# Moving the border between the sample's keys and its values five prompt items forward

### Which function is being tuned?

```python
q_a, kv_cmp, kv_sel, kv_win, g_a, qkv_b, qkv_c, logf, g_m = project(h, pos, w_in, b_forget)
...
# prompt, per block of 128 queries
o_a = nsa_attend(rows(q_a), pos_q, rows(g_a), ck, cv, kvb, wkv[:, :, 0], wkv[:, :, 1], pos_w)
o_b = stick_breaking(rows(q_b), k_b, v_b, pos_q, pos)
o_c = forgetting_attn(rows(q_c), k_c, v_c, rows(cum), cum, pos_q, pos)
...
# sample: keys and values come from pages
kvb = sel_blocks(pad_rows(jnp.concatenate([past(c_sel), kv_sel], axis=1), l_pad))
sb_all = jnp.concatenate([past(c_sb), qkv_b[:, :, 1:]], axis=1)
fox_all = jnp.concatenate([past(c_fox), qkv_c[:, :, 1:]], axis=1)
...
# both: softmax(scores) times values, branches merged by gates, then a SwiGLU FFN
```

### What does the change do?

The border moves from the first turn of item 41 to that of item 36. The turns of items 36 to 40 (the four compressed items of the last pair of NSA heads, and the first selected one) and what stands between them go from the list shared with key parts to the one shared with value parts. No part is added, dropped or changed, and the order within each list stays.

```diff
-    cutoff = parts.index(("turn", 41, 0))
+    cutoff = parts.index(("turn", 36, 0))
     plan = []
     for a, b in ((parts[:cutoff], dec), (parts[cutoff:], val)):
```

### What does the profiler show before the change?

One profiled execution on the slowest core, in us unless ns is written; L12 is line 12 of the kernel. 1 busy time (PEld: TensorE's weight loads), 2 busy tenths in 40 slices (PEclk: granted clock), 3 DMA queues, 4 the chain that ended last, 5 costly groups with the idle time before them and its releaser, 6 DMA issues.

```text
span 2857.6 us, 43023 instructions
## 1 busy us (share of the span) xinstructions
PE 2562.0 (90%) x13426; PEld 1973.9 (69%) x13426; DVE 932.8 (33%) x1861; ACT 545.2 (19%) x1396; POOL 641.4 (22%) x564
## 2 busy tenths in 40 slices
PE   4997788877899999999999877888779999999997
PEld 3886544444588888888888764444447887888886
DVE  3103455421132442333231145553112325323423
ACT  1013222212322111110000232222131221111100
POOL 0000022111132334444300001111211333344431
PEclk8998799877899999999999988998789999999999
DMA  6252334235232222221424233341531222222121
GB/s 192 67 137 73 95 102 123 78 106 148 75 104 75 74 89 89 89 71 61 136 90 130 71 102 90 111 129 36 175 117 65 83 89 89 69 80 89 61 82 50
DMA packets 288297, 270.90 MB, mean 95 GB/s; under 512 B 50882, under 2 KB 249746, under 8 KB 287810
## 3 DMA queue, kind: packets, MB, share of 16 engines
q1 hardware_dynamic: 271266, 258.43, 29.6%
q10 hardware_dynamic: 16800, 9.61, 1.1%
HBM read 258.36 MB, written 17.97 MB: 97 GB/s over the span
## 4 chain that ended last, share of the span: by engine, by line
PE 76%; SPq 8%; DVE 6%; issue 5%; ACT 2%; POOL 2%; DMA 1%; ACTq 0%; DVEq 0%; POOLq 0%
PE ps L1080 32%; PE ps L1206 8%; PE ps L611 6%; PE ps L679 5%; PE ps L680 5%; SPq L586 3%; PE ps L976 2%; PE ps L901 2%; PE ps L840 2%; POOL ring L1546 2%; SPq L583 2%; PE ps L797 1%; PE ps L645 1%; PE ps L644 1%; PE ps L686 1%
## 5 line engine op out<-in xcount | busy, mean ns | idle before, releaser
L1546 POOL TENSOR_SCALAR ring<-ring,rr,gnat 128x31 f32<-128x31 f32 (+2 forms) x192 | 100.6, 534 | 1053.1 <-DVE rr L1778 1053.1
L1080 PE MATMUL ps<-hT,ring 128*128 128x260 f32 x1344 | 306.4, 385 | 5.6 <-DVE hT L1660 5.6
L1080 PEld LDWEIGHTS ps<-hT,ring 128*128 128x128 f32 x1344 | 257.0, 191 | 46.3 <-DVE hT L1660 6.4
L1080 PE MATMUL ps<-hT,units 128*128 128x260 f32 x928 | 213.2, 382 | 0.0
L611 PE MATMUL ps<-cst,units 128*128 128x128 f32 x960 | 159.5, 299 | 52.9 <-DMA units<-in_cache_nsa_cmp_kv 15.3
L1080 PEld LDWEIGHTS ps<-hT,units 128*128 128x128 f32 x928 | 176.3, 190 | 27.1
L679 PE MATMUL ps<-hT,ring 128*128 128x260 f32 x640 | 193.6, 384 | 0.0
L680 PE MATMUL ps<-hT,ring 128*128 128x260 f32 x640 | 193.3, 384 | 0.0
L611 PEld LDWEIGHTS ps<-cst,units 128*128 128x128 f32 x960 | 113.5, 151 | 95.7 <-DVE arena L1853 31.8
L611 PE MATMUL ps<-cst,ring 128*128 128x128 f32 (+1 forms) x464 | 104.9, 315 | 78.4 <-POOL ring L1546 39.4
L1080 PE MATMUL ps<-arena,units 128*128 128x260 f32 x704 | 158.1, 383 | 0.4 <-DVE arena L2016 0.4
(11 more groups left out here) (320 smaller groups left out, 4476.6 us busy)
## 6 DMA issues: line engine op xcount, KB each, us to landing
ring<-in_w_in SPq DMA_DIRECT2D x20, 2048.0 KB, 8.0
units<-in_cache_fox_kv SPq DMA_DIRECT2D x256, 128.0 KB, 2.2
units<-in_cache_sb_kv SPq DMA_DIRECT2D x256, 128.0 KB, 2.2
ring<-in_w_ffn_gate SPq DMA_DIRECT2D x22, 1024.0 KB, 5.4
ring<-in_w_ffn_up SPq DMA_DIRECT2D x22, 1024.0 KB, 7.9
ring<-in_w_ffn_down SPq DMA_DIRECT2D x16, 1408.0 KB, 6.3
units<-in_cache_nsa_cmp_kv SPq DMA_DIRECT2D x128, 128.0 KB, 2.6
units<-in_cache_nsa_sel_kv SPq DMA_DIRECT2D x256, 64.0 KB, 1.9
```

The lines of the kernel that those rows point to most:

```text
L1080: last = mm(ps[:, bank, 0:H2], w[:, k, :], a[:, k, :], start=first and k == 0, stop=True, skip_group_check=True)
L1546: last = nc.gpsimd.tensor_scalar(p, p, one, gnat[:, i, c:c + 1], ALU.mult, ALU.mult)
```

### How fast was the old version?

| | us |
|---|---|
| Median of three runs | 2857.06 |
| Lowest, highest | 2855.72, 2859.64 |
| Profiled execution, its own time | 2859.41 |
| Span of the profile | 2857.6 |
| PE (TensorE matmul) busy | 2562.0 |
| DVE (VectorE) busy | 932.8 |
| POOL (GpSimd) busy | 641.4 |
| ACT (ScalarE) busy | 545.2 |

### What was expected?

The prediction took small waits that the other list fails to fill, not one engine, as the bound. Gains of 10 and 4 us less 9 us gave net 5 us per layer, 10 in all: 2847 us, range 2828 to 2868.

### Did it help?

The edit cost 0.56% of the run time.

| | before | after |
|---|---|---|
| Median of six runs each, us | 2857.41 | 2873.87 |
| Lowest to highest, us | 2855.72 to 2860.24 | 2868.69 to 2876.96 |
| Profiled execution, its own time, us | 2859.41 | 2876.96 |
| Span of the profile, us | 2857.6 | 2875.2 |
| Mean granted clock over the span | 0.931 | 0.926 |

The ratio after to before is 1.0056, with a 95% interval of 1.0044 to 1.0067: slower by 16.5 us.

A forecast was written before the change was run, and what follows sets the result against it.

The forecast's parts named there:

- Value parts wait for transfers; spread wider, 10 us per layer come back: Value stretch: five waits for stick-breaking units take 14.3 us; about a quarter more prompt work between pairs gains 10 us per layer.
- Dense keys save 4 us per layer: Key stretch: waits for GpSimd's scaling and ScalarE's copies, 18.3 and 14.1 us, shrink with denser filler; gain 4 us per layer.
- The bare run costs 9 us per layer in waits and clock: Nearly bare items behind the border grow from about six to seven and a half, compressed ones first; 9 us per layer lost.
- The 1.96 us wait for a copy: TensorE's wait at 586.84 us before the change, cited as an example of items behind the border running nearly bare.
- The waits at the stick-breaking heads stay or grow a little: Waits for the stick-breaking heads, 9.8 us before the change, were to stay or grow a little.
- the first term: Value parts' waits for transfers, credited with a gain of 10 us per layer from more prompt work between pairs.
- The way to the other side: Bare compressed items expose 3 us each, clock near 0.66 longer, 15 us per layer; about 2870 us; slower by over 0.2%: 0.22.

### Why was the prediction wrong?

The forecast was 2847 us, faster by 10; measured were 2873.87 us, slower by 16.5.

**Main cause.** The border carried the sample's six chain parts (softmax and stick-breaking steps between keys and values) five items forward, to slots where TensorE has little to do while ScalarE and VectorE, which work through one list in order, are busy with the sample. With the keys packed tighter alone, and chain and values left at item 41, the kernel took 2861.35 us (ratio 1.0015, interval 0.9999 to 1.0030). With the chain parts moved up as well and the value parts left where they were it took 2877.10 us (ratio 1.0057, interval 1.0040 to 1.0074), as much as the whole change (1.0056). Between these two runs the stretch ahead of the first value part holds the same work and grows from 68.4 to 78.3 us. Its idle time grows from 17.0 to 22.7 us, and PE's waits for exponentials in it from 3.0 to 9.2 us; the two longest, 4.26 and 3.22 us, are for exponentials that stand behind the sample's functions on ScalarE. The rest of the growth is busy time at a lower clock (0.70 to 0.64). How much of that the chain brings is not shown: after the change this stretch ran at 0.70 in one layer and at 0.66 in the other.

The runs show that the place of the chain parts costs; why this place does is read from the timelines. After the change TensorE had one short turn left to do before it needed the exponential behind the logarithm. With the keys alone it had the turns of a selected item and 16 matmuls of values to do first, and no wait for an exponential was above 0.8 us. Two features changed together: the items beside the chain are compressed ones (the 4.26 us wait), and the chain parts stand nearer to an item's exponential, with its predecessor's turns all or nearly all done (the 3.22 us wait, which falls among selected items). No run moved the chain parts within their items alone, so which of the two weighs more stays open.

**Value parts wait for transfers; spread wider, 10 us per layer come back: wrong, and the step that turned the sign.** The waits did go, from 14.3 to 4.3 us in the first layer. The time did not: from sample 0 to sample 5 the values took 84.0 us before and 84.6 us after, with 20.0 and 19.9 us of TensorE idle. A wait row was read as a price, but loads set the pace of this stretch, and any other wait in it is free as long as it fits in theirs. When VectorE's order was changed so that 7.5 us of waits for GpSimd vanished, 9.8 us of load waits came back, and the stretch took 83.8 us. When half of the value loads were left out as well, it took 64.1 us. What the wider spread did buy is that two more items passed in about the same time (ten instead of eight).

**Dense keys save 4 us per layer: right, and too small.** Idle time in the key stretch fell by 13.6 us over both layers (76.4 to 62.8), 6.8 per layer.

**The bare run costs 9 us per layer in waits and clock: near in size, but its reason was incomplete.** Idle time between keys and values rose by 16.9 us over both layers (20.5 to 37.4), 8.4 per layer, and the clock of the stretch fell from 0.77 to 0.70 in the first layer. The reason given was the compressed items' own chain on VectorE; the longest waits were for ScalarE, held by the sample. The 1.96 us wait for a copy, which the forecast read as the mark of a bare item, was already one of these: before the change that copy (L1401) stood behind the sample's second exponential (L1448), which waited for VectorE.

```profile
585.99 0.42 ACT L1448 ACTIVATE arena<-arena 128x256 f32<-128x256 f32 x1 [3.48 <-DVE arena L1894]
586.31 0.47 ACT L1401 ACTIVATE ring<-ps 128x384 f32<-128x384 f32 x1
```

**The waits at the stick-breaking heads stay or grow a little: they grew.** Idle time from the first head to the end of the values rose from 23.9 to 30.4 us over both layers. Fewer value parts are left there as cover, and the wait of the second head grew from 4.88 us (the row below, before) to 6.73 us. With the values left in place the idle time was 23.9 again, and the total no better: idle time ahead of the first value part was 45.3 us over both layers instead of 37.4.

```profile
719.14 2.08 PE L872 MATMUL ps<-ring,cst 128*128 128x512 f32 x2 [4.88 <-DVE ring L1796]
```

**The sum.** With the idle times as measured, per layer: keys −6.8, ahead of the values +8.4, samples 0 to 5 +0.4, then +1.3 and +3.2, together +6.6 before rounding, or 13.2 us over both layers of the 16.5 measured. The rest is of the size of the clock's spread between runs. The forecast added up −10, −4 and +9; with the first term at nothing it would have been 5 us per layer slower. The way to the other side that the forecast named (bare compressed items, a clock near 0.66, loads that still gate values, 2870 us) comes within 4 us of the measured time, but partly by luck: it charged 15 us per layer for the bare items, where idle time rose by 8.4, still let half of the load waits count as gain, and had nothing for the sample's chain or the 3.2 us at the stick-breaking heads.

### What carries over to other kernels?

Before crediting a wait, measure the distance between two landmarks on either side of the stretch and ask what sets it: where transfers pace a stretch, taking away one wait only lets another take its place, and an experiment with half of the transfers tells this quickly. When two lists are interleaved in proportion, moving the border also moves every part behind it; look at where short, dependent parts land, and at what TensorE has left to do between such a part and the next result that it needs from the same engine. In-order engines that serve both lists pass one list's delay to the other, so the slot of a part counts, and not only the density.

### What did the runs show of the hardware?

With half of the value loads left out, TensorE's idle time between samples 0 and 5 fell by 12.8 us (20.05 to 7.23), but the stretch by 19.7 us: the granted clock rose from 0.79 to 0.90, and the same matmuls took 56.9 us instead of 63.8. That the shorter waits raised the clock is not shown. Less idle time did not always come with a higher clock: this stretch had 20.0 us of it at 0.74 before the change, and 23.2 us at 0.78 with the keys packed tighter alone.

The switch of ScalarE's function tables showed only its load: 1.28 us each, with the next function 0.01 us behind it. The two loads and the logarithm between them took 3.02 us (548.36 to 551.38). The Trainium skill, "ScalarE: Activation LUTs", section "What ACT_TABLE_LOAD costs", gives 1283 ns for the load, with which these rows agree, and another 1380 ns of drain per switch, which no row here shows; the measurement decides.
